# Attention scores of the first block in array quarters, copied per half of the partitions

**Profile.** The page is one execution under the profiler, slowest core; times in us unless marked ns, Lnnn a source line. Parts: engine busy times, 40 slices in busy tenths (PEclk is TensorE's granted clock), DMA queues, the critical chain, the costliest instruction groups (busy, mean ns, idle before and its releaser), DMA issues. The chain is left out here.

```text
span 1605.2 us, 26943 instructions
## 1 busy us (share of the span) xinstructions
PE 1562.3 (97%) x11520; PEld 1285.4 (80%) x11520; DVE 820.0 (51%) x1262; ACT 609.6 (38%) x977; POOL 380.0 (24%) x319
## 2 busy tenths in 40 slices
PE   8999999999999999999999899999999999999997
PEld 7897778888888888888877777779779888888877
DVE  6886523653333333355687977547527432333334
ACT  5444423344232231443465654434345322222222
POOL 0121211212011010241174341022023420330234
PEclk9999999999999999999999999999999999999999
DMA  6243122242323223233222111123122233232211
GB/s 244 80 139 121 59 76 79 92 144 79 105 79 106 82 102 105 79 105 123 100 81 80 36 40 65 55 106 106 53 79 72 86 105 105 79 104 85 100 62 70
DMA packets 30998, 147.27 MB, mean 92 GB/s; under 512 B 3232, under 2 KB 8992, under 8 KB 15904
## 3 DMA queue, kind: packets, MB, share of 16 engines
q1 hardware_dynamic: 30880, 145.56, 26.2%
HBM read 139.26 MB, written 6.29 MB: 91 GB/s over the span
## 5 line engine op out<-in xcount | busy, mean ns | idle before, releaser
L169 PE MATMUL ps<-zr,wh 128*128 128x512 f32 (+2 forms) x4028 | 1164.8, 376 | 9.6 <-ACT wh L178 6.9
L169 PEld LDWEIGHTS ps<-zr,wh 128*128 128x128 f32 x4028 | 724.2, 190 | 158.5 <-ACT wh L178 7.2
L169 PE MATMUL ps<-zr,wl 128*128 128x512 f32 (+2 forms) x2008 | 743.1, 372 | 0.0
L181 POOL TENSOR_TENSOR zf<-zf 128x512 f32<-128x512 f32 (+1 forms) x230 | 272.6, 1192 | 713.7 <-ACT zf L175 482.8
L169 PEld LDWEIGHTS ps<-zr,wl 128*128 128x128 f32 x2008 | 378.2, 189 | 71.3
L181 DVE TENSOR_TENSOR wl<-raw,wh 128x1024 fp32r<-128x1024 f32 (+2 forms) x243 | 302.6, 1285 | 197.9 <-ACT wh L178 197.6
L178 ACT ACTIVATE wh<-raw 128x1024 fp32r<-128x1024 f32 (+2 forms) x243 | 240.5, 1037 | 176.1 <-PE ps L169 173.7
L175 ACT ACTIVATE zf<-zf 128x512 f32<-128x512 f32 (+2 forms) x232 | 127.8, 561 | 366.5 <-DVE zf L181 251.9
L181 DVE TENSOR_TENSOR zf<-ps,zf 128x512 f32<-128x512 f32 (+3 forms) x172 | 98.2, 578 | 169.4 <-PE ps L169 142.9
L169 PE MATMUL ps<-zf 64*64 64x64 f32 (+6 forms) x3800 | 155.2, 243 | 14.3 <-issue 4.1
L169 PEld LDWEIGHTS ps<-zf 64*64 64x64 f32 (+3 forms) x3800 | 117.6, 145 | 51.9 <-issue 34.1
(11 more groups left out here) (91 smaller groups left out, 581.4 us busy)
## 6 DMA issues: line engine op xcount, KB each, us to landing
raw<-in_wstream SPq DMA_DIRECT2D x116, 1024.0 KB, 4.8
zf<-in_xT SPq DMA_DIRECT2D x16, 256.0 KB, 3.1
raw<-in_wstream SPq DMA_DIRECT2D x4, 768.0 KB, 4.1
x_scratch<-zf SPq DMA_DIRECT2D x8, 256.0 KB, 2.1
zf<-x_scratch SPq DMA_DIRECT2D x8, 256.0 KB, 4.9
out<-zf SPq DMA_DIRECT2D x16, 128.0 KB, 1.7
zf<-in_cu SPq DMA_DIRECT2D x1, 1256.0 KB, 8.9
zf<-in_memT SPq DMA_DIRECT2D x1, 1024.0 KB, 5.7
```

The lines of the kernel that those rows point to most:

```text
L169: return self.raw.matmul(out_, l, x, start=start, stop=stop)
L181: return self.raw.tensor_tensor(out_, a, b, o)
```

**Starting point.**

| | before |
|---|---|
| time, median of 3 runs | 1607.04 us (1604.29 to 1608.69) |
| profiled execution: time, span | 1607.06 us, 1605.2 us |
| TensorE matmul busy | 1562.3 us (97%) |
| TensorE weight load busy | 1285.4 us (80%) |
| VectorE busy | 820.0 us (51%) |
| ScalarE busy | 609.6 us (38%) |
| GpSimd busy | 380.0 us (24%) |
| predicated copies of the scores, first to last start | 97.8 to 178.1 us |

**Task.**

```python
def gla_chunk_step(S, inp):
    """S: (B,H,DK,DV) state after previous chunks. Chunk inputs q,k (B,H,C,DK), v (B,H,C,DV), log-decay (B,H,C,DK)."""
    qc, kc, vc, ac = inp
    b = jnp.cumsum(ac, axis=2)
    decay = jnp.exp(-jnp.abs(b[:, :, :, None, :] - b[:, :, None, :, :]))
    scores = jnp.einsum('bhtk,bhsk,bhtsk->bhts', qc, kc, decay)
    o = jnp.einsum('bhts,bhsv->bhtv', scores, vc) + jnp.einsum('bhtk,bhkv->bhtv', qc * jnp.exp(b), S)
    ...
```

**Patch.** Each 128x128 product of two chunks is replaced by two 64x64 products, one for each chunk, which write the two diagonal blocks. The copy of a bank is replaced by two copies, each of one half of the partitions and of the 64 columns of that half in each of the four products.

```diff
--- before.py
+++ after.py
@@ -1620,13 +1620,16 @@
                 if lv < 6:
                     e.wait_ge(("gla.fk", lv, 1), ("gla.fq", lv, 1))
                 for tl in range(2):
-                    cs = slice((2 * tp + tl) * 128, (2 * tp + tl + 1) * 128)
                     for i in range(2):
-                        for par in range(2):
-                            K, rows_ = ("gla.sc", lv, 2 * tp + par), slice(64 * par, 64 * par + 64)
-                            t = e.mm(ps(*K)[:, (2 * tl + i) * 128:(2 * tl + i + 1) * 128], kk[i][rows_, cs], qq[i][rows_, cs])
-                            if (tl, i) == (1, 1):
-                                t.then_inc(*e.up("mm", *K))
+                        for ch in range(2):
+                            c0 = (2 * tp + tl) * 128 + 64 * ch
+                            o0 = (2 * tl + i) * 128 + 64 * ch
+                            for par in range(2):
+                                K, rows_ = ("gla.sc", lv, 2 * tp + par), slice(64 * par, 64 * par + 64)
+                                t = e.mm(ps(*K)[64 * ch:64 * ch + 64, o0:o0 + 64], kk[i][rows_, c0:c0 + 64],
+                                         qq[i][rows_, c0:c0 + 64])
+                                if (tl, i, ch) == (1, 1, 1):
+                                    t.then_inc(*e.up("mm", *K))
 
             def gla_turn(i):
                 b = ps("gla.kt", i)
@@ -2464,8 +2467,11 @@
             def gla_score(lv, tp):
                 for z in (2 * tp, 2 * tp + 1):
                     e.wait_ge(("mm", "gla.sc", lv, z), ("gla.sc", lv - 1, z))
-                    e.raw.copy_predicated(v4(SC[z]), mask4(f"g{lv}"),
-                                          v4(ps("gla.sc", lv, z)[:, :])).then_inc(*e.up("gla.sc", lv, z))
+                    for ch in range(2):
+                        c = slice(64 * ch, 64 * ch + 64)
+                        t = e.raw.copy_predicated(v4(SC[z])[c, :, c], mask4(f"g{lv}")[c, :, c],
+                                                  v4(ps("gla.sc", lv, z)[:, :])[c, :, c])
+                    t.then_inc(*e.up("gla.sc", lv, z))
 
             def gla_ends(i):
                 v3 = bs(i, 16, 528).rearrange("p (a b) -> p a b", b=64)
```

**After the run.** Change in run time: -0.29%.

| | before | after |
|---|---|---|
| time, median of 10 runs each | 1604.51 us | 1600.21 us |
| range of the runs | 1602.34 to 1608.69 us | 1596.62 to 1605.09 us |
| ratio, 95% interval | | 0.9971 (0.9962 to 0.9981) |
| profiled execution: span | 1605.2 us | 1598.1 us |
| TensorE matmul busy | 1562.3 us | 1554.0 us |

The account below looks back on a forecast made before the run. TensorE was taken to set the pace from about 97 to 180 us; 1607.0 - 5.7 for quicker weight loads + 1 for VectorE's added copy work gave 1602.3, forecast as 1602.5 us, between 1599.5 and 1606.5.

Parts of the forecast that it names:

- TensorE bounds the stretch and a spared microsecond reaches the end: From about 97 to 180 us TensorE sets the pace; time spared there reaches the end unless VectorE's slack runs out.
- a step's loads would take 0.56 us: In each of 14 score steps, 32 quarter-array loads take 0.56 us instead of 0.97, not the slower row's 0.74.
- this is worth 0.41 us a step, 5.7 us in all: Quicker weight loads save TensorE 0.41 us in each of 14 score steps, 5.7 us; 3.2 us at the slower pace.
- the copies would cost VectorE up to 3.9 us more: VectorE's 28 copies become 56 of 256 elements, up to 141 ns more per old copy, 3.9 us in all.
- nearly all of this falls into VectorE's idle time: The copies' added VectorE work mostly falls into idle time, as next-level products need the matmuls; about 1 us left for it.
- the kernel would end slower if VectorE had no real slack and the quarters ran at the slower pace: Without VectorE slack from 97 to 125 us, weight splits delay TensorE: about 1608 us, or 1613; slower by over 0.3%: 0.06.

**Why the prediction was right on the time, and where its sum was off.**

The forecast was 1602.5 us from the 1607.0 first measured, a gain of 4.5 us, with faster by over 0.3% a little less likely than no clear change; the gain measured was 4.3 us (1604.51 to 1600.21), 0.29% by the ratio. That the two gains lie 0.2 us apart is in part luck: gain and loss were both larger than forecast, and the interval of the ratio, 0.19% to 0.38%, is some 3 us wide. The time itself came out 2.3 us below the forecast, mostly because the median before fell from 1607.0 us (3 runs) to 1604.5 (10 runs).

The main cause of the gain is that the score products of the changed kernel run side by side in four quarters of TensorE's array, while TensorE sets the pace. In its quarter a load follows the last after some 58 ns, where it took 112 in one of two halves, and so the weight loads of a score step fell from 0.97 to 0.56 us. With the same products ordered so that each quarter was used up before the next, a step's loads took 1.40 us and the kernel 1610.2 us, slower than the 1604.4 us of the kernel before beside it. About 6.6 us were gained, and some 2.9 us given back as waits behind VectorE's longer copies and on GpSimd.

In what follows, the stretch of the scores runs from the weight loads of the first score step to the first ScalarE instruction behind the last step: 86.07 us before, 82.35 after.

- That TensorE bounds the stretch and a spared microsecond reaches the end: right in the stretch. With the new products and the old copies it shrank by 5.6 us, with one new wait of 0.9 us. The end of the kernel shows it only as far as the spread of the runs allows: with the changed kernel the stretch shrank by 3.7 us and the median by 4.3.
- That a step's loads would take 0.56 us, by a row of quarter-array products elsewhere in the kernel, and not the slower 0.74: right for every step but one, which took 0.59. In the slower row the first loads start two at a time, about 58 ns after the two before; in the changed kernel four do. The page "TensorEngine Tiling (Array Packing)" of the Trainium skill, section "Key Properties", says that different tiles of the array can load weights and multiply in parallel; the 0.56 against 1.40 us of the two orders agrees.
- That this is worth 0.41 us a step, 5.7 us in all: sized a little low. The matmuls behind the last load also end sooner (0.69 us a step against 1.16), so from one step to the next it was 3.61 us instead of 4.08, and 14 x 0.47 = 6.6 us.
- That the copies would cost VectorE up to 3.9 us more: sized low, 6.1 us (18.9 to 25.0). Per copy the estimate held (447 ns against 436), but it left out that the old copies overlapped (1.34 us for two of 731 ns), while four half copies stand one behind the other (1.84 us).
- That nearly all of this falls into VectorE's idle time, since the next products need the matmuls and not the copies, with 1 us left for it: this step failed. The products do not read what the copies write, but what they read is made by instructions that wait in line behind the copies. Before the first score step of level 5 the line is: copies, then the eviction of a tile on VectorE, then ScalarE, then a multiplication on GpSimd, and only then GpSimd's two products for level 5. That chain had 0.1 us of slack before; after, TensorE waited 1.6 us for it. Near 120 us TensorE waited another 0.7 us for an operand that VectorE wrote behind eight half copies and a weight split. The two places made the way from one score step to the next 1.7 and 1.1 us longer than the quicker products alone would have it. With the old copies put back the wait near 120 us vanished and the 1.6 us wait fell to 0.9; with the half copies alone and the old products the stretch grew by 0.9 us, nearly all of it before level 5; and with GpSimd's products moved ahead of that multiplication the 1.6 us wait vanished altogether. So about 1.9 us of the loss belong to the longer copies (1.1 of them only together with the quicker products), and 0.9 us to TensorE having become faster than a chain that was just in time.
- That the kernel would end slower if VectorE had no real slack and the quarters ran at the slower pace: such waits came and cost 2.8 us, but the quarters ran at the quick pace and gained 6.6 us.

So the gain in the stretch was 0.9 us larger than forecast and the loss nearly 2 us larger (2.9 against 1), and the two errors partly cancel: 3.7 us against a forecast of 4.7. Of the loss, 6.6 - 3.7 = 2.9 us, the two places account for 2.8. Whether the old copies or the moved products make the whole kernel faster than the changed one is not shown: 1600.3 and 1599.6 us against 1600.2, within the intervals.

**What to carry to other kernels.**

When products are small enough for a quarter of the array, put neighbours in different quarters; the same products in a bad order can be slower than the larger ones that they replace. When an engine that sets the pace gets faster, look for the chains that were just in time, and look at each engine's own list: what waits in line behind an instruction depends on it, even if it reads nothing of it. Splitting this copy by partitions saved nothing per instruction (447 ns on 64 partitions, 434 on 128) and lost the overlap with the next one; count the elements along the free axis, and look whether neighbours overlap.

**What the runs showed of the hardware.**

- A predicated copy from PSUM took 447 ns for 64 partitions of 256 elements and 434 ns for 128 partitions of 256.
- The instruction behind a predicated copy of 128 partitions and 512 elements started some 0.11 us before the copy ended; behind a copy of 64 partitions it started 0.01 to 0.03 us after the end.
- 32 quarter-array f32 loads took 0.56 us when neighbours were in different quarters and 1.40 us in runs of eight in one quarter, more than the 0.97 us of the 16 half-array loads of the kernel before. In one quarter a load started about 58 ns after the last, in one half (64 rows, 128 columns) about 112 ns.
- VectorE's two f32 products of 512 elements took 1.45 us when GpSimd had all but ended, 2.49 us in the changed kernel and 3.14 us in the kernel before, both beside GpSimd's products. The page "SBUF — State Buffer" of the Trainium skill, section "Who interferes with whom", describes a pair of ports shared by the two engines; these three durations agree with it.
